# Packing the token slots of four experts into 192 columns instead of 256 in a two-layer decoder step

**Profile.** The page is one execution under the profiler, slowest core; times in us unless marked ns, Lnnn a source line. Parts: engine busy times, 40 slices in busy tenths (PEclk is TensorE's granted clock), DMA queues, the critical chain, the costliest instruction groups (busy, mean ns, idle before and its releaser), DMA issues. The chain is left out here.

```text
span 1644.1 us, 25906 instructions
## 1 busy us (share of the span) xinstructions
PE 1585.7 (96%) x9622; PEld 857.9 (52%) x9684; DVE 488.9 (30%) x1303; ACT 440.4 (27%) x848; POOL 231.1 (14%) x645
## 2 busy tenths in 40 slices
PE   9889999999999999999999999999999999999996
PEld 7664644454444544447567776645444454444542
DVE  2626522222222222223023333722222222222224
ACT  1244322222222222223022332522222222222223
POOL 0000211111111111100010300031212112121110
PEclk9889999999999999999999989999999999999998
DMA  9978999998899988948278476999899998999981
GB/s 310 332 268 305 367 387 376 376 378 351 357 377 376 377 351 361 373 198 321 77 298 312 175 293 227 404 355 390 354 357 379 374 376 352 358 377 377 373 354 56
DMA packets 107041, 540.77 MB, mean 329 GB/s; under 512 B 10805, under 2 KB 14773, under 8 KB 72820
## 3 DMA queue, kind: packets, MB, share of 16 engines
q1 hardware_dynamic: 105264, 536.82, 84.2%
q0 software_dynamic: 1664, 3.26, 0.6%
q10 hardware_dynamic: 68, 0.08, 0.0%
HBM read 535.69 MB, written 59.58 MB: 362 GB/s over the span
## 5 line engine op out<-in xcount | busy, mean ns | idle before, releaser
L1420 PE MATMUL ps<-ring,arena 128*64 128x512 f32 x2048 | 450.4, 592 | 0.0
L1420 PEld LDWEIGHTS ps<-ring,arena 128*64 128x64 f32 x2048 | 147.1, 137 | 291.5 <-issue 291.5
L1442 PE MATMUL ps<-ring,arena 128*64 128x512 f32 x1024 | 233.8, 598 | 1.6 <-ACT arena L1537 1.6
L1390 PE MATMUL ps<-arena 128*128 128x256 bf16 (+1 forms) x1792 | 207.0, 272 | 2.7 <-POOL arena L1374 2.7
L1390 PEld LDWEIGHTS ps<-arena 128*128 128x128 bf16 (+1 forms) x1792 | 174.4, 97 | 32.1 <-POOL arena L1374 4.3
L1458 PE MATMUL ps<-arena 128*128 128x512 bf16 x682 | 162.2, 379 | 9.9 <-issue 9.9
L1374 POOL TENSOR_SCALAR arena<-arena 128x64 bf16<-128x64 f32 x384 | 165.4, 456 | 13.1 <-POOLq L1371 13.1
L1366 POOL COPY arena<-misc 128x64 f32 (+1 forms) x64 | 15.2, 238 | 975.2 <-POOLq L1363 804.2
L1531 ACT ACTIVATE arena<-ps 128x512 f32<-128x512 f32 x128 | 76.4, 597 | 228.1 <-PE ps L1390 228.1
L1588 DVE CAST arena<-ps 128x256 bf16<-128x256 f32 x64 | 27.1, 424 | 363.5 <-PE ps L1404 363.5
L1607 DVE TENSOR_TENSOR arena<-ps,arena 128x512 f32<-128x512 f32 x124 | 85.7, 691 | 154.8 <-ACT arena L1544 154.8
(11 more groups left out here) (328 smaller groups left out, 1299.3 us busy)
## 6 DMA issues: line engine op xcount, KB each, us to landing
ring<-in_w_exp_gate SPq DMA_DIRECT2D x128, 1024.0 KB, 8.7
ring<-in_w_exp_up SPq DMA_DIRECT2D x128, 1024.0 KB, 10.8
ring<-in_w_exp_down SPq DMA_DIRECT2D x128, 1024.0 KB, 7.8
out_dil_kv_sample<-in_cache_dil_kv SPq DMA_DIRECT2D x8, 4080.0 KB, 34.4
ring<-in_w_in_odd SPq DMA_DIRECT2D x6, 3072.0 KB, 16.8
out_dil_kv_sample<-in_cache_dil_kv SPq DMA_DIRECT2D x8, 2032.0 KB, 21.9
ring<-in_cache_dil_kv SPq DMA_DIRECT2D x4, 2048.0 KB, 9.5
ring<-in_cache_dil_kv SPq DMA_DIRECT2D x32, 256.0 KB, 8.9
```

What stands on the lines that cost most here:

```text
L1390: ins = pe.matmul(ps[:, TOK_A + k % 2, (c % 2) * 2 * P:(c % 2 + 1) * 2 * P], xb[0:m, tile, c * P:(c + 1) * P], pm[0:m, :, tile // 3, :], s ...
L1420: ins = pe.matmul(ps[64 * u:64 * u + CAP, WORK, :], MO["xg"][:, q, c, u * CAP:(u + 1) * CAP], w[:, c], start=c == 0, stop=c == NC - 1)
L1442: ins = pe.matmul(ps[64 * u:64 * u + CAP, TOK_A + hf, :], MO["hT"][:, j, 64 * u:64 * u + CAP], w[:, j, hf * BANK:(hf + 1) * BANK], start=j ...
```

**Starting point.**

| | before |
|---|---|
| median of 3 runs (lowest, highest) | 1645.66 us (1639.06, 1648.07) |
| span of the profiled execution | 1644.1 us |
| TensorE busy | 1585.7 us, 96% |
| VectorE, ScalarE, POOL busy | 30%, 27%, 14% |
| mean granted TensorE clock | 0.985 of full speed |
| transfers | 540.77 MB, mean 329 GB/s |

**Computes.**

```python
def moe_ffn(x, w_router, router_bias, w_gate, w_up, w_down, ws_gate, ws_up, ws_down):
    scores = sigmoid(x @ w_router)                       # 288 x 64
    biased = scores + router_bias
    # the best 4 of 8 groups of experts by the sum of their two best, then the best 8 experts of those
    top_e = top_k(where(group_mask, biased, -inf), 8)
    gate = scores[top_e] / sum(scores[top_e]) * ROUTED_SCALE
    for each token and each of its 8 experts e:
        routed += gate * ((silu(x @ w_gate[e]) * (x @ w_up[e])) @ w_down[e])   # 1024 -> 256 -> 1024
    shared = (silu(x @ ws_gate) * (x @ ws_up)) @ ws_down
    return routed + shared
```

**Change tried.**

`pm` becomes one matrix of 192 columns for four experts. Expert e of a group of four has a window of 64 columns that starts at column 0, 42, 86 or 128, so that neighbouring windows overlap. VectorE counts the tokens of each expert and runs a scan over the counts: the first slot of an expert is the larger of its window's start and the end of the expert before it. If all experts then end within their windows, one pass holds up to 64 slots for each. If not, the first slots go back to the windows' starts and a pass has 42 slots for each expert. POOL writes the comparisons of even and of odd experts, which don't overlap, to two halves of `eo`, and adds them to `pm`. The turn of a pair becomes two matmuls for each tile of tokens, one for each expert's window. Slots of a window that belong to a neighbour get a gate of zero (`rows`). The counts are multiplied first, the gates (`moe_gates_dve`) are made after the second part of the remainders, and the `s_pgt` counts lose their offset of two.

```diff
+WINDOWS = (0, 42, 86, 128)
+REGION = 192
+NARROW = 42
+PASSES = -(-NT // NARROW)
...
         def moe_pos_pe(pe, L):
-            pe.wait_ge(s_sel, L + 1)
+            pe.wait_ge(s_sel, 2 * L + 1)
             pe.wait_ge(s_const, 36)
             sel = MO["sel"]
+            for u in range(3):
+                ins = pe.matmul(ps[:, 3, 0:NE], ones, sel[:, u, :], start=u == 0, stop=u == 2)
+            ins.then_inc(s_ps, 1)
...
+            ch(v.tensor_copy(counts[:, 1:1 + NE], ps[:, 3, 0:NE]))
+            ch(v.tensor_tensor_scan(own, counts[:, 0:NE], starts, 0.0, ALU.add, ALU.max))
+            ch(v.tensor_tensor(lead, own, starts, ALU.subtract))
+            ch(v.tensor_tensor(ends, lead, counts[:, 1:1 + NE], ALU.add))
+            ch(v.tensor_reduce(sm[:, 6:7], ends, AX.X, ALU.max))
+            ch(v.tensor_scalar(sm[:, 7:8], sm[:, 6:7], float(CAP), None, ALU.is_le))
+            ch(v.tensor_scalar(lead, lead, sm[:, 7:8], None, ALU.mult))
+            ch(v.scalar_tensor_tensor(out=M["tab"], in0=slots_wide, scalar=sm[:, 7:8], in1=slots_narrow, op0=ALU.mult,
+                                      op1=ALU.add))
+            ch(v.tensor_tensor(M["lead_sel"], lead.unsqueeze(1).broadcast_to([P, 3, NE]), sel, ALU.mult))
+            v.wait_ge(s_ps, 2 * L + 2)
 
             ch(v.scalar_tensor_tensor(out=pos, in0=ps[:, 2, 0:3 * NE].rearrange("p (t e) -> p t e", t=3), scalar=1.0,
                                       in1=sel, op0=ALU.add, op1=ALU.mult))
-            ch(v.tensor_scalar(pos, pos, -1.0, None, ALU.add))
+            ch(v.scalar_tensor_tensor(out=pos, in0=pos, scalar=-1.0, in1=M["lead_sel"], op0=ALU.add, op1=ALU.add))
...
+            pool.wait_ge(s_sel, 2 * L + 1)
+            pool.memset(eo_flat, 0.0).then_inc(s_pm[L], 1)
             pool.wait_ge(s_pos, L + 1)
-            pool.sem_inc(s_pgt[L], 2)
...
             def slots_of(i, first=False):
-                for q in range(2):
-                    n = 2 * i + q
-                    pool.wait_ge(s_pgt[L], n + 1)
-                    if not first:
-                        pool.wait_ge(s_ga[L], 4 * i)
...
+                pool.wait_ge(s_pm[L], PM_STEPS * i + 1)
+                pool.sem_inc(s_pm[L], 1)
+                pool.tensor_copy(cur, MO["pos"][:, :, bass.ds((i % 16) * 4, 4)]).then_inc(s_pm[L], 1)
+                pool.tensor_copy(MO["pad"][:, 0:1], misc[:, bass.ds(6 + i // 16, 1)]).then_inc(s_pm[L], 1)
+                pool.wait_ge(s_pm[L], PM_STEPS * i + 4)
+                pool.sem_inc(s_pm[L], 1)
+                pool.tensor_scalar(slots, MO["tab"], MO["pad"][:, 0:1], None, ALU.add).then_inc(s_pm[L], 1)
+                pool.wait_ge(s_pm[L], PM_STEPS * i + 6)
+                pool.sem_inc(s_pm[L], 1)
+                for k in range(2):
                     for t in range(3):
-                        for u in range(2):
-                            ins = pool.tensor_scalar(pm[:, q, t, u * CAP:(u + 1) * CAP], slots, pos[:, t, u:u + 1], None,
+                        for e in range(k, 4, 2):
+                            ins = pool.tensor_scalar(eo[:, k, t, WINDOWS[e]:WINDOWS[e] + CAP], slots, cur[:, t, e:e + 1], None,
                                                      ALU.is_equal)
                     ins.then_inc(s_pm[L], 1)
-                    pool.wait_ge(s_pm[L], 6 * n + 6)
+                pool.wait_ge(s_pm[L], PM_STEPS * i + 9)
+                if not first:
+                    pool.wait_ge(s_ga[L], 4 * i)
+                    pool.wait_ge(s_pgt[L], 2 * i)
+                pool.tensor_tensor(pm, eo[:, 0], eo[:, 1], ALU.add).then_inc(s_pm[L], 1)
+                if first:
+                    pool.wait_ge(s_sel, 2 * L + 2)
+                pool.wait_ge(s_pm[L], PM_STEPS * i + 10)
+                pool.sem_inc(s_pm[L], 1)
+                for q in range(2):
+                    pool.tensor_copy(turn_b[:, q, :, P:P + 6].rearrange("p t (k u) -> p t k u", u=2),
+                                     gparts[:, :, :, bass.ds((i % 16) * 4 + 2 * q, 2)]).then_inc(s_pm[L], 1)
...
-                    ins = pe.matmul(ps[:, TOK_A + k % 2, (c % 2) * 2 * P:(c % 2 + 1) * 2 * P],
-                                    xb[0:m, tile, c * P:(c + 1) * P], pm[0:m, :, tile // 3, :],
+                    ins = pe.matmul(ps[:, TOK_A + k % 2, (c % 2) * REGION:(c % 2 + 1) * REGION],
+                                    xb[0:m, tile, c * P:(c + 1) * P], pm[0:m, tile // 3, :],
                                     start=tile == 0, stop=tile == 6)
...
-                ins = pe.matmul(ps[:, turn_bank(q), at:at + w], pm[0:m, q, t, :], turn_b[0:m, q, t, P - m:P + 6],
-                                start=True, stop=True)
+                for u in range(2):
+                    first = WINDOWS[2 * q + u]
+                    ins = pe.matmul(ps[CAP * u:CAP * u + CAP, turn_bank(q), at:at + w], pm[0:m, t, first:first + CAP],
+                                    turn_b[0:m, q, t, P - m:P + 6], start=True, stop=True)
...
             def turned(n, q):
 
-                v.wait_ge(s_pgt[L], n + 3)
+                v.wait_ge(s_pgt[L], n + 1)
+                filled = MO["rows"][:, bass.ds(n % (NE // 2), 1)]
...
-                v.tensor_copy(MO["gsum"][:, 0:12].rearrange("p (t g) -> p t g", t=2),
-                              ps[:, turn_bank(q), 0:2 * (P + 6)].rearrange("p (t m) -> p t m", t=2)[:, :, P:P + 6])
...
+                v.tensor_scalar(MO["gsum"][:, 0:12].rearrange("p (t g) -> p t g", t=2),
+                                ps[:, turn_bank(q), 0:2 * (P + 6)].rearrange("p (t m) -> p t m", t=2)[:, :, P:P + 6],
+                                filled, None, ALU.mult)
...
-                moe_gates_dve(v, L)
                 moe_pos_dve(v, L)
                 moe_shared_dve(v, L, 1)
                 moe_rest_dve(v, L, 1)
+                moe_gates_dve(v, L)
+                moe_rows_dve(v, L)
                 moe_pairs_dve(v, L)
```

More of the change, by code:

```diff
@@ L47 @@
 BIG = 1e30
+FAR = 65536.0
 LRU_TILES = 4
@@ L102, in tables @@
     before = (g8[None, :] < g8[:, None]).astype(np.float32).reshape(1, 64)
+    window = np.arange(CAP)
+    wide = (window >= NARROW).astype(np.float32)
+    starts = np.array([REGION * (e // 4) + WINDOWS[e % 4] for e in range(NE)])
     misc = np.concatenate([
-        valid, 1 - valid, np.tile(np.arange(1, PASSES + 1) * CAP, (P, 1)),
-        np.tile(np.arange(PASSES * CAP), (P, 1)), np.tile(before, (P, 1)), (-8 * slopes[h])[:, None],
+        valid, 1 - valid, np.tile(np.arange(PASSES) * NARROW, (P, 1)),
+        np.tile(window - FAR * wide, (P, 1)), np.tile(FAR * wide, (P, 1)), np.tile(starts, (P, 1)),
+        (row % CAP)[:, None], np.tile(before, (P, 1)), (-8 * slopes[h])[:, None],
         (h[:, None] == g8[None, :])], axis=1)
@@ L168, in build @@
         thresholds = misc[:, 6:6 + PASSES]
-        iota0 = 6 + PASSES
-        before = misc[:, iota0 + PASSES * CAP:iota0 + PASSES * CAP + 64]
-        row_slope = misc[:, iota0 + PASSES * CAP + 64:iota0 + PASSES * CAP + 65]
+        slots_narrow, slots_wide, starts = (misc[:, 6 + PASSES + 64 * k:6 + PASSES + 64 * k + 64] for k in range(3))
+        row_slot = misc[:, MISC - NH - 66:MISC - NH - 65]
+        before = misc[:, MISC - NH - 65:MISC - NH - 1]
+        row_slope = misc[:, MISC - NH - 1:MISC - NH]
         row_head = misc[:, MISC - NH:MISC]
@@ L204, in build @@
                      ("xb", (8, D // 2)), ("own_gate", (2,)), ("gsum", (18,)), ("h", (DE,)), ("hT", (2, P)),
-                     ("sg", (DE,)), ("pgt", (2, NT // 2)), ("pm", (2, 3, P // 2)), ("grest", (3, NE)), ("gparts", (9, NE // 2)),
+                     ("sg", (DE,)), ("pgt", (2, NT // 2)), ("pm", (3, REGION // 2)), ("cur", (3, 4)), ("slots", (CAP,)), ("pad", (20,)), ("grest", (3, NE)), ("gparts", (9, NE // 2)),
                      ("wr", (NC, NE)), ("lgt", (NTP,)), ("rb", (NE,)), ("scores", (3, NE)), ("biased", (3, NE)), ("top", (24, 8)),
                      ("gs", (3, 8)), ("gt", (3, 64)), ("eq", (3, 64)), ("rank", (3, 8)), ("t8", (3, 8)),
-                     ("rep", (3, NE)), ("sel", (3, NE)), ("gate", (3, NE)), ("pos", (3, NE)), ("cnt", (16,)), ("cur", (2, CAP + 6)), ("xg", (2, NC, P))])
+                     ("rep", (3, NE)), ("sel", (3, NE)), ("gate", (3, NE)), ("pos", (3, NE)), ("cnt", (16,)), ("counts", (66,)),
+                     ("own", (NE,)), ("lead", (NE,)), ("ends", (NE,)), ("lead_sel", (3, NE)), ("rows", (NE // 2,)), ("tab", (CAP,)),
+                     ("eo", (2, 3, REGION // 2)), ("xg", (NC, REGION))])
         MO["shg"], MO["sh"] = (MO["yb"].rearrange("p k n -> p (k n)")[:, k * 2 * NT:(k + 1) * 2 * NT].rearrange(
@@ L1169, in moe_pos_pe @@
                                     start=u == 0, stop=u == t)
-            for u in range(3):
-                ins = pe.matmul(ps[:, 2, 3 * NE:4 * NE], ones, sel[:, u, :], start=u == 0, stop=u == 2)
             ins.then_inc(s_ps, 1)
```

76 lines of the change are left out of this document (42 added, 34 removed).

**Predicted.** TensorE was taken as the bound, busy 33.92 of 34.24 us a round. Span: 1644.1 - 47.8 (gathers) + 7.7 (turns) + 5.8 (heads) = 1609.8 us, so a median of 1611 us; range 1596 to 1630.

**Outcome.** The edit saved 2.2% of the run time.

| | before | changed |
|---|---|---|
| median (lowest, highest) | 1644.4 us (1639.06, 1648.07), 4 runs (one more than ahead of the prediction) | 1609.35 us (1607.44, 1609.92), 4 runs |
| span of the profiled execution | 1644.1 us | 1608.1 us |
| VectorE, ScalarE, POOL busy | 30%, 27%, 14% | 32%, 27%, 19% |

The ratio is 0.9779, 95% interval [0.9761, 0.9798]: faster by 2.2%. The forecast was 1611. TensorE is busy 1556.5 us, 97% of the span.

The account below looks back on a forecast made before the run.

Parts of the forecast that it names:

- The gathers' 26.7 ns each, load hidden: Gathers on TensorE: 64 fewer columns save 26.7 ns each with the weight load still covered, 1792 x 26.7 ns = 47.8 us.
- No rounds added: Loops over expert groups: the fullest experts have 57 and 56 tokens, so both layers take one pass of 16 rounds.
- Turns +0.12: Each turn on TensorE: six matmuls for three, three changes of array form, 0.12 us more; 64 turns, +7.7 us.
- 0.45 us from its first matmul to the down: Sign for the turn: 0.45 us from its first matmul to the down projection.
- Nothing for VectorE, POOL and ScalarE in the loop, none for the transfers: In the loop: added VectorE and POOL work and ScalarE's smaller copies cost nothing; transfers, 31.5 of 32.99 us a round, still fit.
- Heads +5.8: Ahead of each layer's loop, where TensorE waits for POOL: 2 x 2.9 = +5.8 us.
- two first uses of the addition at 2.9 us: POOL's new addition, a kind not yet run, pays a first use ahead of each loop, 2 x 2.9 us.
- the 4 to 5 that I gave as the sign: Sign for the heads: TensorE idle 4 to 5 us before the first gather.
- The 2.86 us: POOL's first comparison batch took 5.35 us against 2.49 later; the 2.86 us between were read as first use.
- The bound of -1 to +9: Bounds on the heads' +5.8 us: -1 and +9, the upper with a granted clock that falls while TensorE waits.
- The figure of about 6 us: The skill's first call on POOL: two of those would add 12 us in place of 5.8; not adopted.
- the range that I took from a copy (0.75 to 1.5): POOL's addition over 576 columns: 0.75 us at the rate of a recorded copy, 1.5 at half of it.

**Why the forecast was right, step by step.**

- **The gathers' 26.7 ns each, load hidden.** Right. 3.07 to 2.33 us a run is 0.74 x 64 = 47.4 us, against 47.8. Shown by the runs with 256 and with 128 columns.
- **No rounds added.** Right, 1792 gathers.
- **Turns +0.12.** Right in size (0.13) and in mechanism: three changes of form after, two before, 0.1 each, shown by the runs with all rows, two changes worth 0.20 and one worth 0.10, and by the starts within a turn. "0.45 us from its first matmul to the down" was loosely said: 0.37 lie between these, and 0.09 is the change ahead of its first matmul.
- **Nothing for VectorE, POOL and ScalarE in the loop, none for the transfers.** Right. POOL's busy time in a round rose from 6.03 to 8.28 us and VectorE's from 8.27 to 8.52, and the round is the sum of TensorE's terms: 34.24 - 1.48 + 0.26 = 33.02, measured 33.01.
- **Heads +5.8.** The step that failed. The term was made of two first uses of the addition at 2.9 us; the addition paid none. TensorE was idle for 2.4 us ahead of the first gather and not for the 4 to 5 that I gave as the sign. Each head cost 0.5 from selection to gather, and layer 1's then 1.6 more at half clock, 2.6 in all. The 2.86 us were in the earlier trace rows, but I read their cause wrongly: it is the conflict with the remainders, which was there before, stays about the same size after (3.06), and is paid once because they run once. The bound of -1 to +9 held it. The figure of about 6 us that I quoted from the Trainium skill (GPSIMD Engine Reference, section Instruction dispatch) is stated there for the first call of freshly loaded code; no run here shows such a call.
- **What made up for it, by luck.** 5.8 forecast and 2.6 measured are 3.2 us too dear, yet the span came out 1.7 under the forecast 1609.8. The difference is the 1.98 of the profiled start, less 1.03 in the rest of the stretch between the loops, and 0.6 by which the loops gave less than the 40.1 forecast. The first two have nothing to do with the change, and all are sizes of single executions.

| term of the span | forecast | measured |
|---|---|---|
| gathers and turns | -40.1 | -39.5 |
| heads, with what the clock adds | +5.8 | +2.6 |
| start, and between the loops | 0 | +2.0, -1.0 |
| sum | -34.3 | -36.0 |

The measured column adds up to -35.9, by rounding.

What is only argued: that the half clock of layer 1 follows from the gap. It went with it in every trace of that head that I read with gathers of 192 columns: idle 2.35, 2.35, 2.34, 2.34, 2.37, 2.35 and 2.21 us ahead of the first gather gave first runs of 4.05, 3.81, 3.97, 3.95, 3.79, 3.74 and 4.14 us; idle 0.86, 0.86 and 0.90 gave 2.49 each time. The kernel before with all rows in its turn kept the full clock there after 1.80 us (3.24, as before). In layer 0 gaps of 2.34 to 2.41 left it at 2.50, so the gap alone doesn't decide, and what else does stayed open. Not tried was another order: the remainders behind POOL's first batch. The gathers read what the remainders make, so it would trade one wait for another.

**What to carry to other kernels.**

Where one engine fills every round, price each edit by the distance of starts of its instructions, not by their recorded lengths: a load recorded at 97 ns was hidden in a pitch of 56. Small matmuls that use fewer rows or another column form than their neighbours cost 0.1 us at each change of form, and zero rows save the changes of rows. Before work moves to another engine, see what that engine holds up later: six comparisons on VectorE took POOL off the path and put TensorE's shared work back by 1.1 us. And before an unusually long first batch is called a first use, see what the other engine ran beside it.

**What the runs showed of the hardware.**

- A gather of N columns behind a 128x128 bfloat16 weight load costs 56 ns at 128, 83 at 192 and 109.6 at 256 columns, at 2.4 GHz: the columns and 3 ns.
- Each change of the array's form, of its rows (128 to 32) or its column width (128 to 64), held the next matmul up by 0.1 us. The Trainium skill, TensorEngine Tiling (Array Packing), section Tiling Modes, says that changing the mode drains the engine and gives no price; here it is 0.1.
- Two 64-wide matmuls in different column halves ran as a pair: with all rows in use six turn matmuls, four of 134 columns and two of 38, took 0.17 us, where their 612 columns one after the other are 0.255 at 2.4 GHz.
- POOL's first batch is 3.1 us longer beside 3.6 us of VectorE subtractions with both operands in SBUF (and the gate steps behind them) and 0.3 longer beside 0.6 us of them, and VectorE's 0.29 us instruction takes 1.03 beside POOL's addition.
- An addition of 128x576 bfloat16 on POOL takes 1.27 us, 2.2 ns a column, the upper half of the range that I took from a copy (0.75 to 1.5). Six comparisons of 128x64 took POOL 2.5 us and VectorE 1.13.
- 407 GB/s in a round at a DMA share of 1.00 held no engine up.
